# Two 256-column matmuls with the same weights made one of 512 columns, in a split-precision product

### What does this kernel compute?

```python
def in_proj(x, norm_w, w_in):
    h = rmsnorm(x, norm_w) @ w_in          # 1024 -> 5640 columns
    ...
def merge_and_mlp(x, y_a, y_b, gate_a, gate_b, w_out, norm2_w, w_up, w_down):
    mixed = jax.nn.sigmoid(gate_a) * y_a + jax.nn.sigmoid(gate_b) * y_b
    h = x + mixed @ w_out                                       # 1024 x 1024
    u = jnp.square(jax.nn.relu(rmsnorm(h, norm2_w) @ w_up))     # 1024 -> 4096
    return h + u @ w_down                                       # 4096 -> 1024
```

### Which lines change?

In the q, k and v units behind the first, the output projection and the MLP (all but its last unit), the high and low parts of the data lie in one tensor (`x2`, `m2`), so that for the first 256 tokens one matmul streams low and high values, 512 columns, past the high weights. The two halves land in two halves of one PSUM bank; low weights x high values is then added to the second half. VectorE sums the two halves: in the q, k, v and up units with a reduction, in the others with one more addition into `ht`. The copy or relu that ScalarE did over 520 columns is cut in two, of which the part of 256 waits for that sum (in the q, k and v units VectorE writes the sum itself to `mq`).

```diff
+        def double_product(pe, u, slot, x, before_k=None):
+            both = ps[:, slot * 1024:slot * 1024 + 512]
+            first, rest = both[:, 256:512], ps[:, slot * 1024 + 512:slot * 1024 + 256 + NT]
+            for k in range(KT):
+                if before_k is not None:
+                    before_k(k)
+                high, low = w_high[:, u % 2, k, :], w_low[:, u % 2, k, :]
+                start, stop = k == 0, k == KT - 1
+                pe.matmul(both, high, x[:, :, k, 0:256], start=start, stop=stop, skip_group_check=True)
+                pe.matmul(rest, high, x[:, 1, k, 256:NT], start=start, stop=False, skip_group_check=True)
+                pe.matmul(rest, high, x[:, 0, k, 256:NT], start=False, stop=False, skip_group_check=True)
+                pe.matmul(first, low, x[:, 1, k, 0:256], start=False, stop=stop, skip_group_check=True)
+                last = pe.matmul(rest, low, x[:, 1, k, 256:NT], start=False, stop=stop, skip_group_check=True)
+            return last
...
 # ScalarE, q, k and v units
-                    A(mq[:, m % 2], mix_ps(u), ACT.Copy).then_inc(unit_out, 1)
+                    if u == 0:
+                        A(mq[:, m % 2], mix_ps(u), ACT.Copy).then_inc(unit_out, 1)
+                    else:
+                        act.wait_ge(S["both_in"], m)
+                        A(mq[:, m % 2, 256:NT], mix_ps(u)[:, 256:NT], ACT.Copy).then_inc(unit_out, 1)
...
 # ScalarE, MLP, up units
-                        A(rel[:, i % 2], unit_ps((U_MLP + i) % 2), ACT.Relu).then_inc(S["rel_out"], 1)
+                        A(rel[:, i % 2, 256:NT], unit_ps((U_MLP + i) % 2)[:, 256:NT], ACT.Relu)
+                        act.wait_ge(S["both_in"], g * 8 + (11 + i + 1))
+                        A(rel[:, i % 2, 0:256], rel[:, i % 2, 0:256], ACT.Relu).then_inc(S["rel_out"], 1)
...
 # VectorE, q, k and v units, ahead of split_low
+            def first_tokens(u, m):
+                v.wait_ge(unit_done, u + 1)
+                if m >= 2:
+                    v.wait_ge(S["mq_turned"], m - 1)
+                both = ps[:, u % 2 * 1024:u % 2 * 1024 + 512]
+                v.tensor_reduce(mq[:, m % 2, 0:256], both.rearrange("p (o c) -> p c o", o=2), AX.X, ALU.add)\
+                    .then_inc(S["both_in"], 1)
...
 # VectorE, output projection
+                TT(ht[:, j, 0:256], by_low(out_slot(j)), ht[:, j, 0:256], ALU.add).then_inc(S["low_in"], 1)
+                v.wait_ge(S["low_in"], j + 1)
                 TT(ht[:, j], out_ps(j), ht[:, j], ALU.add).then_inc(S["h_out"], 1)
...
 # VectorE, MLP, down units and up units, ahead of split_low
+                        if not (last and j == 7):
+                            TT(ht[:, j, 0:256], by_low((U_MLP + i) % 2), ht[:, j, 0:256], ALU.add).then_inc(S["low_in"], 1)
+                            v.wait_ge(S["low_in"], g * 8 + (8 + j + 1))
...
+                    else:
+                        v.wait_ge(unit_done, g * 16 + (U_MLP + i + 1))
+                        both = ps[:, (U_MLP + i) % 2 * 1024:(U_MLP + i) % 2 * 1024 + 512]
+                        v.tensor_reduce(rel[:, i % 2, 0:256], both.rearrange("p (o c) -> p c o", o=2), AX.X, ALU.add)\
+                            .then_inc(S["both_in"], 1)
...
 # TensorE: product(...) becomes double_product(...) in these units
```

More of the change, by code:

```diff
@@ L225, in hybrid_step @@
         w_low = at("w_low", [P, 2, KT, P], F32R)
-        xh = at("xh", [P, KT, NT], F32R)
-        xl = at("xl", [P, KT, NT], F32R)
+        x2 = at("x2", [P, 2, KT, NT], F32R)
+        xl, xh = x2[:, 0], x2[:, 1]
         hw = at("hw", [P, KT, NT], F32, split_at + 16384)
@@ L337, in hybrid_step @@
         gate_b = at("gate_b", [P, 8, NT], F32, d0)
-        mh = at("mh", [P, KT, NT], F32R, r1)
-        ml = at("ml", [P, KT, NT], F32R, r1 + 16640)
+        m2 = at("m2", [P, 2, KT, NT], F32R, r1)
+        ml, mh = m2[:, 0], m2[:, 1]
         sga = at("sga", [P, NT], F32, r1 + 53248)
@@ L385, in hybrid_step @@
             mh_out ml_out h_out sq2_out ssum_ready hx_h hx_l rel_out relsq_out uu_ready uh_out ul_out yt_turned
-            hw_out h_half sq_half sum_half yf_sums yf_root yf_inv ys_done y_act y_dve v_scaled vb_masked vb_turned att_norm att_turned""".split()
+            hw_out both_in low_in h_half sq_half sum_half yf_sums yf_root yf_inv ys_done y_act y_dve v_scaled vb_masked vb_turned att_norm att_turned""".split()
         S = {n: sem(n) for n in names}
@@ L465, in product, with out_slot, by_low @@
             return last
+        def double_product(pe, u, slot, x, before_k=None):
[12 more added lines that the diff above has]
+            return last
+        def out_slot(j):
+            return (U_OUT + j) % 2 + (2 if j < 2 else 0)
+        def by_low(slot):
+            return ps[:, slot * 1024:slot * 1024 + 256]
         def out_ps(j):
@@ L1328, in z_silu @@
                     .then_inc(*did(f"z_out{m - NC12}"))
+            def first_tokens(u, m):
[5 more added lines that the diff above has]
+                    .then_inc(S["both_in"], 1)
             n_red = 0
             for u, (kind, j, _) in enumerate(UNITS1[:U_C]):
+                if u and kind in "qkv":
+                    first_tokens(u, u if u < 4 else u - 1)
                 if u != 4:
@@ L1923, in _ @@
                 else:
-                    product(pe, u, unit_ps(u % 2), xh, xl, before_k=between).then_inc(unit_done, 1)
+                    if kind in "qkv":
+                        double_product(pe, u, u % 2, x2, before_k=between).then_inc(unit_done, 1)
+                    else:
+                        product(pe, u, unit_ps(u % 2), xh, xl, before_k=between).then_inc(unit_done, 1)
                 if u == 5:
@@ L2339, in _, with mlp @@
                     pe.wait_ge(S["mix_ready"], 7 if j < 2 else 8)
-                product(pe, u, out_ps(j), mh, ml,
+                double_product(pe, u, out_slot(j), m2,
                         before_k=(lambda k: pe.wait_ge(S["ml_out"], k + 1)) if j == 0 else None).then_inc(unit_done, 1)
-            def mlp(g):
+            def mlp(g, last=False):
                 for i in range(16):
@@ L2355, in mlp @@
                         wait_u = lambda k: pe.wait_ge(S["hx_l"], k + 1)
-                    rh, rl = (xh, xl) if i < 8 else (mh, ml)
-                    product(pe, u, unit_ps(u % 2), rh, rl, before_k=wait_u).then_inc(unit_done, 1)
-                    if i == 0 and isinstance(g, int):
+                    if last and i == 15:
+                        product(pe, u, unit_ps(u % 2), mh, ml).then_inc(unit_done, 1)
+                    else:
+                        double_product(pe, u, u % 2, x2 if i < 8 else m2, before_k=wait_u).then_inc(unit_done, 1)
+                    if i == 0 and isinstance(g, int) and g == 0:
                         pe.wait_ge(S["ssum_ready"], 8)
                         for a, b in ((0, 256), (256, NT)):
-                            last = mm(unit_ps(2)[:, a:b], ones, ssum[:, a:b], start=True, stop=True)
-                        last.then_inc(*did("ss_sums"))
+                            end = mm(unit_ps(2)[:, a:b], ones, ssum[:, a:b], start=True, stop=True)
+                        end.then_inc(*did("ss_sums"))
             mlp(0)
-            with pe.Fori(1, 4) as g:
+            with pe.Fori(1, 3) as g:
                 mlp(g)
+            mlp(3, True)
             def turn_rows(t, first, ks):
```

### Where does the old version spend its time?

The page is one execution under the profiler, slowest core; times in us unless marked ns, Lnnn a source line. Parts: engine busy times, 40 slices in busy tenths (PEclk is TensorE's granted clock), DMA queues, the critical chain, the costliest instruction groups (busy, mean ns, idle before and its releaser), DMA issues.

```text
span 958.9 us, 21255 instructions
## 1 busy us (share of the span) xinstructions
PE 931.3 (97%) x8658; PEld 877.0 (91%) x8658; DVE 514.8 (54%) x716; ACT 400.1 (42%) x694; POOL 237.0 (25%) x140
## 2 busy tenths in 40 slices
PE   6999999999997998999999999999999999999997
PEld 6999999998986776678899999999999999999997
DVE  5237598988887644332256657743443344334444
ACT  7435545556753455422222334422442145124433
POOL 2006975667779002000000004570000000000000
PEclk9999999999997999999999999999999999999999
DMA  8666696676686388679634942323333332253312
GB/s 251 175 229 209 206 305 191 194 221 194 202 261 195 100 253 275 217 239 294 198 89 133 284 119 82 107 79 102 89 88 89 98 98 88 88 150 113 94 37 89
DMA packets 184173, 156.50 MB, mean 163 GB/s; under 512 B 9217, under 2 KB 146123, under 8 KB 183702
## 3 DMA queue, kind: packets, MB, share of 16 engines
q1 hardware_dynamic: 165126, 141.33, 48.0%
q10 hardware_dynamic: 18968, 14.07, 4.8%
HBM read 146.51 MB, written 8.95 MB: 162 GB/s over the span
## 4 chain that ended last, share of the span: by engine, by line
PE 89%; DVE 4%; ACT 2%; POOL 2%; DMA 1%; issue 1%; SPq 1%; ACTq 0%; DVEq 0%
PE ps L462 72%; PE ps L2152 3%; PE ps L2161 3%; PE ps L2004 2%; PE ps L1823 2%; POOL ring L775 1%; PE ps L1971 1%; PE ps L2174 1%; PE ps L1994 1%; PE ps L2228 1%; DMA w_raw<-in_w_in 1%; PE ps L2181 1%; DVE lg L1277 1%; PE ps L1861 1%; DVE w_low L451 1%
## 5 line engine op out<-in xcount | busy, mean ns | idle before, releaser
L462 PE MATMUL ps<-xh,w_high 128*128 128x256 f32 x1216 | 256.8, 292 | 1.3 <-DVE w_low L451 0.9
L462 PE MATMUL ps<-xl,w_high 128*128 128x256 f32 x1216 | 245.4, 283 | 0.0
L462 PE MATMUL ps<-xh,w_low 128*128 128x256 f32 x1216 | 245.2, 283 | 0.0
L451 DVE TENSOR_TENSOR w_low<-w_raw,w_high 128x1024 fp32r<-128x1024 f32 x123 | 161.4, 1312 | 149.9 <-ACT w_high L446 149.6
L446 ACT ACTIVATE w_high<-w_raw 128x1024 fp32r<-128x1024 f32 x124 | 131.2, 1058 | 260.2 <-PE ps L462 258.8
L462 PEld LDWEIGHTS ps<-xh,w_high 128*128 128x128 f32 x1216 | 187.8, 189 | 17.9 <-issue 13.0
L462 PEld LDWEIGHTS ps<-xh,w_low 128*128 128x128 f32 x1216 | 189.1, 189 | 0.0
L462 PEld LDWEIGHTS ps<-xl,w_high 128*128 128x128 f32 x1216 | 189.0, 189 | 0.0
L775 POOL TENSOR_TENSOR ring<-ring,qb 128x1024 f32<-128x1024 f32 x64 | 153.0, 2414 | 109.0 <-DVE mtqk L1292 52.1
L462 PE MATMUL ps<-ml,w_high 128*128 128x256 f32 (+1 forms) x640 | 128.9, 283 | 0.0
L462 PE MATMUL ps<-mh,w_low 128*128 128x256 f32 (+1 forms) x640 | 128.9, 283 | 0.0
(11 more groups left out here) (378 smaller groups left out, 1117.6 us busy)
## 6 DMA issues: line engine op xcount, KB each, us to landing
ring<-in_cache_k SPq DMA_DIRECT2D x128, 256.0 KB, 3.2
ring<-in_cache_v SPq DMA_DIRECT2D x128, 256.0 KB, 3.5
w_raw<-in_w_in SPq DMA_DIRECT2D x66, 256.0 KB, 4.1
w_raw<-in_w_up SPq DMA_DIRECT2D x64, 256.0 KB, 3.1
w_raw<-in_w_down SPq DMA_DIRECT2D x64, 256.0 KB, 2.9
w_raw<-in_w_in ACTq DMA_DIRECT2D x24, 256.0 KB, 4.3
w_raw<-in_w_out SPq DMA_DIRECT2D x16, 256.0 KB, 3.3
ht_dram<-ht ACTq DMA_DIRECT2D x1, 2080.0 KB, 15.0
```

What stands on the lines that cost most here:

```text
L451: dve.tensor_tensor(w_low[:, u % 2], w_raw[:, u % 4], w_high[:, u % 2].bitcast(F32), ALU.subtract).then_inc(S_lo, 1)
L462: last = pe.matmul(out[:, a:b], w[:, u % 2, k, :], x[:, i, a:b], start=(first + i == 0 and w is w_high and x is rhs_h), stop=(first + i == ...
```

### How long did it take before?

| | |
|---|---|
| time, median of 3 | 959.28 us (959.19 to 959.56) |
| span of the profiled execution | 958.9 us |
| TensorE matmul busy | 931.3 us, 97% |
| VectorE busy | 514.8 us, 54% |
| ScalarE busy | 400.1 us, 42% |
| GpSimd busy | 237.0 us, 25% |
| chain that ended last, share of TensorE | 89%, of which 72% of the span at line 462 |

### What was predicted before the run?

The prediction took TensorE to bound the kernel: 959.3 - 16 (matmuls) + 2 (waits in q, k and v), about 946 us with some of the 8 us reading mixed in; 8 in 10 between 940 and 953 us.

### What happened to the run time?

New time over old: 1.0043, so close to no change.

The changed kernel took 964.98 us (median of 8; 963.13 to 966.62), the kernel before 959.92 us in the same runs (median of 8; 959.19 to 962.63): a ratio of 1.0043, 95% interval 1.0028 to 1.0059. It is slower by some 5 us, against a forecast of 946 us. The span of its profiled execution is 964.7 us (958.9 before), with 8,002 matmuls in place of 8,658.

The account below looks back on a forecast made before the run.

Parts of the forecast that it names:

- TensorE bounds the kernel: Whole kernel: TensorE sets the time; MLP units follow one another after 5.77 us without a gap, 48 matmuls at 120 ns.
- What one matmul is worth: Changed units, 656 matmuls fewer: the weight load sets the step, 512 columns take about 216 ns, 24 ns x 656 = 16 us.
- the other reading: Changed units: each matmul has 12 ns of its own, so 656 x 12 ns, 8 us, go; not the one leaned to.
- the sum's 16 us: Gain entered in the forecast for 656 matmuls taken away in 82 units, 24 ns each.
- The waits in the q, k and v units: Transposes in the next unit's middle want the sum 2.9 us after unit end, behind VectorE's other work; 2 us allowed.
- The longer chain in the MLP is hidden: Up units' chain about 1 us longer, ending near 4.7 us; first down unit needs it at 4.9 us: just hidden.
- The way to slower: 512-column matmul takes the full 240 ns; 0.4 us waits in 11 q, k, v units add 4.4: 963.7 us; slower 0.08.

### Why was the prediction wrong?

**TensorE bounds the kernel: right.** It stayed busy for 97% of the span, and behind the first six the units of the MLP follow one another without a gap.

**What one matmul is worth: wrong, and this step failed first.** The prediction read the 120 ns between two matmuls of 256 columns as 107 ns of columns and 12 ns of something else, either each matmul's own or the weight load's. It leaned to the load, so that a matmul of 512 would take 216 ns in place of two steps of 120, a gain of 16 us in all; the other reading would have given 8 us. In the trace after, the next matmul starts 0.23 us behind one of 512, and a unit of the MLP takes 5.754 us in place of 5.768: 0.013 us / 8 = 1.6 ns for each matmul taken away, and, if this holds in all the changed units, 82 units x 0.013 us = 1.1 us: this is what became of the sum's 16 us. So neither reading held. With the columns of the kernel before cut into 256, 132 and 132 in place of 256 and 264, the three took 0.34 us, 0.11 us each; cut into 512 and 8, the two took 0.34 us together. So there is a floor, of about 0.11 us for a load and its matmul, but matmuls of 256 columns lie above it already: their 120 ns are nearly all columns, at 0.44 ns each (395 - 283 ns over 256 columns), and columns are what the change keeps. The comparison with the transposes, 109 ns apart for 128 columns of another type, could not tell the two: 109 ns is about that floor. And from the 4 ns for 8 columns, the prediction took the low end of its 0.42 to 0.5 ns for a column without a reason in the trace; at 0.44 ns, 256 columns are 113 ns of the 120.

**The waits in the q, k and v units: the mechanism was right, the size was off.** The prediction allowed 2 us for transposes that wait for a sum behind VectorE's other work; 5.2 us were lost in the last q, k and v units (from 0.85 us ahead of the kernel before to 4.34 us behind it). This is the main cause of the slowdown. In the longer of two waits VectorE's queue had the sum of a unit behind two reductions of cached keys; it started 3.9 us behind the unit's end (103.91 against 100.01 us), ScalarE's copy and TensorE's transposes waited for it, and TensorE idled 1.3 us in one unit and 2.0 us in another. Behind the second wait the granted clock was 0.50 for some 3 us, which cost 1.6 us more; the prediction had no term for that. With those reductions put behind the sum and the weights' low part, and nothing else changed, the kernel took 960.30 us, 1.0006 of the kernel before (0.9993 to 1.0019), and TensorE had no wait there; with the q, k and v units alone put back, it took 960.25 us, 1.0000 (0.9988 to 1.0013).

**The longer chain in the MLP is hidden: wrong at the start of the MLP, right behind it.** There, behind a reciprocal of 3.4 us, the sum delays the weights' low part; TensorE waits 0.54 us for it, and the low parts come late to the units behind as well: 1.1 us are lost over the first six units, for which the prediction had no term. About what the matmuls win, 1.1 us, goes there: by these figures this is why both repaired kernels come out at the time of the kernel before and not below it. That this loss comes from the sum's place behind the reciprocal is read from the trace; no run took it away. Some 1.1 us won, 5.2 and 1.1 us lost make up the 5 us.

**The way to slower** that the prediction named, a matmul of 512 that takes what two take, and waits behind VectorE's sums, at 963.7 us, is about what came, at 964.98 us. That the two times lie so near is in part luck: there were two long waits with the clock's fall, not eleven of 0.4 us.

### What carries over to other kernels?

Before merging matmuls, find out whether their step is columns or a floor: put a shorter matmul of the same type beside them. Where half the columns keep the step, as 132 did here, merging should pay: two matmuls of 132 columns took some 0.23 us, one of 264 takes 0.12. Where the step is above that floor, as with 256 columns at 0.12 against 0.11 us, it pays next to nothing.

A small operation moved onto an engine that is only 54% busy inherits that engine's queue: ask what stands ahead of it at the moment it is wanted, and what that itself waits for, rather than how long it takes. And a wait of 2 us on TensorE can cost nearly twice its length when the granted clock falls behind it: here 1.6 us on top.

### What did the runs show of the hardware?

Not expected: in the kernel with other cuts TensorE waited twice near 980 us, by the trace for nothing it shows (us in the brackets):

```profile
975.65 0.48 PE L463 MATMUL ps<-xh,w_high 128*128 128x512 f32 x2 [1.75 <-issue]
982.00 0.59 PE L463 MATMUL ps<-xl,w_high 128*128 128x512 f32 x2 [2.79 <-issue]
```

The granted clock then stayed at 0.50, the 1.2 GHz level, through 200 us of a TensorE that was busy all the time, where in the changed kernel it came back within some 3 us of work (columns as in the stretches above):

```profile
950.00:1000.00 50.00, 45.45 (x287) 42.21 (x287) 9.62 (x11) 7.90 (x10) 0.00 (x0) 0.82 0.34 96
1000.00:1050.00 50.00, 50.00 (x157) 42.46 (x158) 7.69 (x9) 8.48 (x12) 0.00 (x0) 0.50 0.11 32
...
1150.00:1200.00 50.00, 50.00 (x237) 50.00 (x236) 7.61 (x9) 6.62 (x9) 0.00 (x0) 0.50 0.00 1
```

What kept it there stays open. Nor did the runs tell what sets the 0.44 ns of a column of this type at the full clock.
